# A mixture-of-experts block on one core: the down-matrix loads move to the scalar engine's DMA queue

## The diff under test

The sync engine's loop keeps the four gate/up chunks and their waits, and loses the two down chunks. The scalar engine now asks for both down chunks of the first expert once the output projection is done (`wo_t`), and for both of expert e + 1 when expert e's last down matmul is done (`yd_t`), ahead of its copy of that expert's result. Before, the first of them was asked for as soon as down chunk 0 had been used, half a down phase earlier. The expert loop of the scalar engine runs to the last but one, and the last expert stands behind it without loads. No matmul, copy or vector operation changes.

```diff
--- before.py
+++ after.py
@@ -456,21 +456,14 @@
 
             def sweep(p):
                 with sp.Fori(0, NE) as e:
-                    for i in range(RING):
+                    for i in range(MRING):
                         slot, full, _ = chunk_slot(i)
-                        if i in (3, 5):
-                            sp.wait_ge((gu_t, yd_t)[i // 5], e + (p * NE + 1))
+                        if i == 3:
+                            sp.wait_ge(gu_t, e + (p * NE + 1))
                         else:
-                            sp.wait_ge(used, e * 4 + (p * NE * 4 + min(i, 3) + 1))
-                        if i >= MRING and isinstance(p, int):
-                            sp.wait_ge(wo_t, 16)
-                        if i < 4:
-                            src = w_gu[0, bass.ds(e, 1), i * 256:(i + 1) * 256, :].rearrange("o (p k) n -> p (o k n)", p=P)
-                            dst = slot
-                        else:
-                            src = w_dn[0, bass.ds(e, 1), (i - 4) * 512:(i - 3) * 512, :].rearrange("o (p k) n -> p (o k n)", p=P)
-                            dst = slot
-                        sp.dma_start(dst, src).then_inc(full, 16)
+                            sp.wait_ge(used, e * 4 + (p * NE * 4 + i + 1))
+                        src = w_gu[0, bass.ds(e, 1), i * 256:(i + 1) * 256, :].rearrange("o (p k) n -> p (o k n)", p=P)
+                        sp.dma_start(slot, src).then_inc(full, 16)
 
             sweeps(sp, sweep, MOST)
             for t in range(2):
@@ -1105,9 +1098,19 @@
                 if k < 14:
                     high_halves(NPJ + k + 2)
 
+            def down_chunks(e):
+
+                for i in range(MRING, RING):
+                    slot, full, _ = chunk_slot(i)
+                    src = w_dn[0, bass.ds(e, 1), (i - 4) * 512:(i - 3) * 512, :].rearrange("o (p k) n -> p (o k n)", p=P)
+                    act.dma_start(slot, src).then_inc(full, 16)
+
             spare = reg_r[:, 2 * D:3 * D]
             table_for(ACT.Sqrt)
             for t in range(2):
+                if t == 1:
+                    act.wait_ge(wo_t, 16)
+                    down_chunks(0)
                 act.wait_ge(h_v, 2 * t + 2)
                 a.activation(spare, x_rows[:, t, :], ACT.Square, accum_out=ssx[:, t:t + 1]).then_inc(ssx_a, 1)
                 act.wait_ge(ssx_v, 4 + t)
@@ -1132,7 +1135,8 @@
             def sweep(p):
                 act.wait_ge(gath_t, p * (NE + 1) + 1)
                 copy(xg, bk[3][:, :].rearrange("p (k s) -> p k s", k=KC)).then_inc(xg_a, 1)
-                with act.Fori(0, NE) as e:
+
+                def one_expert(e):
                     act.wait_ge(clip_v, e * 4 + (p * NE * 4 + 1))
                     a.activation(sigS, gateS, ACT.Sigmoid, scale=ALPHA).then_inc(sig_a, 1)
                     act.wait_ge(pg_t, e + (p * NE + 2))
@@ -1140,7 +1144,15 @@
                     act.wait_ge(gath_t, e + (p * (NE + 1) + 2))
                     copy(xg, bk[3][:, :].rearrange("p (k s) -> p k s", k=KC)).then_inc(xg_a, 1)
                     act.wait_ge(yd_t, e + (p * NE + 2))
+
+                if not isinstance(p, int):
+                    down_chunks(0)
+                with act.Fori(0, NE - 1) as e:
+                    one_expert(e)
+                    down_chunks(e + 1)
                     copy(yS, bk[2][:, :]).then_inc(ys_a, 1)
+                one_expert(NE - 1)
+                copy(yS, bk[2][:, :]).then_inc(ys_a, 1)
 
             sweeps(act, sweep, MOST)
             table_for(ACT.Sqrt)
```

## What the kernel has to compute

```python
def expert_block(args):
    xb, e = args
    hgu = xb @ w_gate_up[e] + b_gate_up[e]
    gate, up = jnp.split(hgu, 2, axis=-1)
    gate = jnp.minimum(gate, SWIGLU_LIMIT)
    up = jnp.clip(up, -SWIGLU_LIMIT, SWIGLU_LIMIT)
    act = gate * jax.nn.sigmoid(SWIGLU_ALPHA * gate)
    return ((up + 1.0) * act) @ w_down[e] + b_down[e]
...
y = y_buf[dest].reshape(n, TOP_K, d)
return jnp.einsum('nk,nkd->nd', gates.astype(t.dtype), y)
```

## Where the time went without the edit

| | before |
|---|---|
| time of the profiled execution | 1245.13 us |
| its span | 1243.3 us |
| TensorE (PE) busy | 1141.2 us, 92% |
| VectorE / ScalarE busy | 348.9 / 228.3 us |
| sync engine's queue: bytes, share of 16 DMA engines | 438.70 MB, 85.0% of the span |
| gate/up chunks: count, size, issue to landing | 128 of 2048 KB, 25.5 us |
| down chunks: count, size, issue to landing | 64 of 2048 KB, 24.0 us |
| mean granted TensorE clock | 0.992 of full speed |

### One profiled run, no edit

One profiled execution on the slowest core, in us unless ns is written; L12 is line 12 of the kernel. 1 busy time (PEld: TensorE's weight loads), 2 busy tenths in 40 slices (PEclk: granted clock), 3 DMA queues, 4 the chain that ended last, 5 costly groups with the idle time before them and its releaser, 6 DMA issues.

```text
span 1243.3 us, 18063 instructions
## 1 busy us (share of the span) xinstructions
PE 1141.2 (92%) x7253; PEld 540.9 (44%) x7253; DVE 348.9 (28%) x823; ACT 228.3 (18%) x435; POOL 109.6 (9%) x106
## 2 busy tenths in 40 slices
PE   5989989999999999999999998999999999999996
PEld 5878867886333333333333333333333333333332
DVE  5886672656111211111111111112111111111112
ACT  4564444554000100000000000000000000000002
POOL 3232223571000000000000000000000000000000
PEclk9899999999999999999999999999999999999999
DMA  9234224446999999999999999999999999999995
GB/s 301 80 136 136 73 93 158 158 180 244 374 429 430 428 430 427 429 430 428 429 428 429 429 429 429 429 427 429 429 428 430 426 429 429 428 430 427 429 428 212
DMA packets 46208, 439.64 MB, mean 354 GB/s; under 512 B 6962, under 2 KB 7044, under 8 KB 21604
## 3 DMA queue, kind: packets, MB, share of 16 engines
q1 hardware_dynamic: 45904, 438.70, 85.0%
q0 software_dynamic: 144, 0.52, 0.1%
q10 hardware_dynamic: 132, 0.04, 0.0%
HBM read 438.20 MB, written 1.05 MB: 353 GB/s over the span
## 4 chain that ended last, share of the span: by engine, by line
DMA 54%; PE 36%; DVE 5%; issue 2%; ACT 2%; POOL 1%; SPq 0%; ACTq 0%; DVEq 0%; POOLq 0%
DMA ring<-in_w_gate_up_dram 53%; PE bank L877 14%; PE bank L580 8%; PE bank L582 4%; PE bank L941 3%; PE bank L869 1%; PE bank L648 1%; PE bank L711 1%; DVE reg_c L1243 1%; DVE reg_x L1338 1%; DVE wl L1204 1%; PE bank L809 1%; PE bank L895 0%; PE bank L860 0%; PE bank L660 0%
## 5 line engine op out<-in xcount | busy, mean ns | idle before, releaser
L877 PE MATMUL bank<-ring,reg_s 128*64 128x512 f32 x2048 | 464.8, 598 | 51.5 <-DMA ring<-in_w_gate_up_dram 48.4
L877 PEld LDWEIGHTS bank<-ring,reg_s 128*64 128x64 f32 x2048 | 136.8, 136 | 375.1 <-issue 237.1
L941 PE MATMUL bank<-last_slots,reg_s 128*64 128x512 f32 x1024 | 226.8, 595 | 0.0
L1532 DVE TENSOR_SCALAR reg_a<-bank 128x512 f32<-128x512 f32 x32 | 22.1, 692 | 723.3 <-PE bank L877 723.3
L941 PEld LDWEIGHTS bank<-last_slots,reg_s 128*64 128x64 f32 x1024 | 70.4, 136 | 133.6 <-issue 118.5
L1137 ACT ACTIVATE reg_a<-reg_a 128x512 f32<-128x512 f32 x32 | 20.1, 629 | 558.7 <-DVE reg_a L1532 558.7
L580 PE MATMUL bank<-uh,wh 128*128 128x272 f32 (+1 forms) x352 | 107.5, 305 | 7.9 <-DVE wl L1204 7.9
L956 ACT ACTIVATE reg_s<-bank 128x512 f32<-128x512 f32 (+8 forms) x113 | 55.9, 495 | 317.6 <-PE bank L941 213.8
L582 PE MATMUL bank<-uh,wl 128*128 128x272 f32 (+1 forms) x352 | 102.9, 292 | 0.0
L580 PE MATMUL bank<-ul,wh 128*128 128x272 f32 (+1 forms) x352 | 102.6, 292 | 0.0
L517 POOL TENSOR_TENSOR wl<-ring,wh 128x512 fp32r<-128x512 f32 x60 | 83.4, 1392 | 123.4 <-ACT wh L956 123.3
(11 more groups left out here) (251 smaller groups left out, 748.1 us busy)
## 6 DMA issues: line engine op xcount, KB each, us to landing
ring<-in_w_gate_up_dram SPq DMA_DIRECT2D x128, 2048.0 KB, 25.5
last_slots<-in_w_down_dram SPq DMA_DIRECT2D x64, 2048.0 KB, 24.0
ring<-in_w_in_dram SPq DMA_DIRECT2D x11, 2048.0 KB, 7.9
ring<-in_w_out_dram SPq DMA_DIRECT2D x4, 2048.0 KB, 8.1
reg_x<-in_x_dram SPq DMA_DIRECT2D x2, 512.0 KB, 3.9
reg_x<-in_x_dram SPq DMA_DIRECT2D x1, 1024.0 KB, 11.9
out_dram<-reg_c SPq DMA_DIRECT2D x2, 512.0 KB, 2.6
reg_c<-in_ffn_norm_w_dram SPq DMA_DIRECT2D x1, 512.0 KB, 10.0
```

Source lines behind the costliest of these rows:

```text
L877: last = mm(bk[up][half * SLOTS:(half + 1) * SLOTS, :], xg[:, k, :], w[:, k % 2, up * D + half * 512:up * D + (half + 1) * 512], start=Fal ...
L941: last = mm(bk[2][half * SLOTS:(half + 1) * SLOTS, :], actT[:, j, i - 4, :], w[:, j, half * 512:(half + 1) * 512], start=(i == 4 and j == ...
L1532: v.tensor_scalar(by_hidden_tile(gateS), hidden_rows(bk[0][:, :]), LIMIT, None, ALU.min).then_inc(clip_v, 1)
```

## Expected

It took the weight stream at 429 GB/s to bound the experts' stage; a 2.6 us hole at the start plus 7.5 us at the end, about 10 us, gave 1255.5 us, range 1247 to 1265.

## Timing with the edit

Run time went up by 0.54%.

With the change the kernel takes 1253.46 us (median of 6 runs, 1249.22 to 1255.53), against 1245.94 us before (6 runs). The ratio is 1.0054, 95% interval 1.0036 to 1.0072: slower. Timed again beside the experiments, the changed kernel took 1254.11 us against 1246.27, ratio 1.0059 (1.0037 to 1.0080).

The account below looks back on a forecast made before the run.

Parts of the forecast that it names:

- the weight stream bound the experts' stage: Experts' stage: DMA engines move about 429 GB/s without a break, 29.4 us per later expert against 26.8 us of TensorE.
- strongest counter-case: Some 28 stream-bound experts: two queues move 2% more, 0.6 us each, 16 us, time 1239 us; chance of faster 0.10.
- the down chunks share the engines half and half: Later experts: down chunks split the DMA engines equally with gate/up chunks needed first; about 1.6 down chunks come early.
- TensorE wait at gate/up chunk 3: Later experts: TensorE waits at the gate/up chunk that starts 15.9 us into the expert; no size given for the wait.
- a hole of 2.6 us in the first refill: Expert 0: gate/up refills end about 332 us, both down chunks wait for 334.6, leaving the DMA stream about 2.6 us empty.
- the stream end 7 to 8 us earlier in the last expert: Last expert: last chunk in by about 18 us instead of 25.9, same TensorE work behind; 7.5 us of the sum.
- the scalar engine's two issues hide behind gate/up chunk 0: Scalar engine: its issues of the two down chunks overlap the first gate/up chunk; no cost was put on them.
- The sum: Whole kernel: 2.6 us of hole at the start plus 7.5 us at the end, about 10 us slower.
- the loss arise in the first and the last expert: Two ends of the experts' stage: the change removes no byte and acts there only, pushing the end out about 10 us.

## Afterwards

### Why the prediction was right, and where one term was too large

The main cause: with the down chunks in a queue of their own, the DMA engines serve both queues half and half (51.6% and 49.0% of them in a stretch of 20 us). Down chunks, needed last in an expert, arrive early and hold their slots (18.6 us after they were asked for, by the median, where TensorE needs them some 24 us after, in the profile after) while gate/up chunks, needed first, arrive late. TensorE then lags the stream by more: when the last expert starts, 16.9 us of stream are left to come with two queues, 23.5 before. That lag stands at the end as time with idle DMA engines. With two queues the experts' stage took 929.5 us against 923.4 before. With the same late asks in one queue it took 924.5, and the whole kernel 1246.43 us against 1246.27. So the split into two queues costs 5.0 of the 6.0 us, the late ask 1.0. Four profiles of kernels with two queues, two of them with some experts put back in one queue, had a stage of 929.5 us each. A second queue fed by another engine than ScalarE was not run.

Point by point:

- The prediction had the weight stream bound the experts' stage, and two queues move the same 429 GB/s: right. Both kernels move 429 GB/s from 400 to 1200 us, and nothing shows of its strongest counter-case, in which two queues move 2% more. The Trainium skill, page "DMA: Bandwidth & Descriptors", section "Issuing engines are not separate DMA queues", says in its own terms that a DMA runs on the same 16 engines whichever engine started it; the trace agrees.
- It had the down chunks share the engines half and half with the gate/up chunks, and TensorE wait at gate/up chunk 3: right. The shares were 51.6% and 49.0%; the wait there was 2.66 us in a long expert, 1.24 before. The same page of the Trainium skill, section "Queues, rings and completion order", has each DMA engine take turns between the queues that have work, packet by packet; the trace's 51.6% and 49.0% agree.
- It had a hole of 2.6 us in the first refill, since the down chunks are asked for only at the end of expert 0: right in kind, 2.0 us by the windows. With the late ask in one queue it was there too, 2.2 us; with down chunk 0 asked for early in two queues it was gone.
- It had the stream end 7 to 8 us earlier in the last expert (25.9 us into it before, about 18 after), with the same work behind: this term was too large. The time from the end of the stream to the end of the last down matmul grew from 6.0 to 10.1 us, by 4.1. I took the moment at which TensorE needs the last chunk for the end of the old stream. The windows have the end 23.5 us into the expert before (1225.2 less 1201.7) and 16.9 after (1225.3 less 1208.4), 6.6 us earlier. And the last expert no longer takes 29.4 us but 27.0, since it waits for nothing, which takes 2.4 us off.
- It had the scalar engine's two issues hide behind gate/up chunk 0: right. The issues for the last expert took until 1209.5 us, ScalarE's copy of the result was done at 1210.1, and the combine that reads it started at 1212.97. In all experts but the last the combine waited for no copy.
- The sum was 10 us for the whole kernel. The stage grew by 2.0 + 4.1, which is 6.1 (measured 6.0), the medians by 7.5. The time of 1253.5 us lies 2 us below the 1255.5 that I gave, within the range. That it lies so near is in part luck, since the stage alone, which is all that the sum was made of, grew by 6.0 and not by 10. What the medians have above the stage, 1.5 us, is not explained: the mixer ahead of it, whose matmuls the change doesn't touch, ended at 305.9 us in one profile of the changed kernel and at 310.1 in another, so single profiles can't say.
- It had the loss arise in the first and the last expert. That needs a correction: the end is only where the lag shows. It isn't the last expert that is slow. With only the last expert's down chunks put behind its gate/up chunks in one queue, the stage stayed at 929.5 us. With the last six so, two of them ran at 26.8 us, the time behind the stream shrank to 5.1 us and the stage to 924.7. With the first eight so and the rest split, expert 8 took 39.1 us and the stage was 929.5 again. The lag is a state. It is entered once the chunks loaded ahead are used up: with the change expert 7 started 196.3 us behind expert 0, 7.1 us more than before, and with the switch at expert 8 one expert took the whole loss. It costs once and not per expert, and two experts in order were enough to leave it.

### What to carry to other kernels

With the DMA engines already full, the second queue brought no bytes here; it only gave away the order in which they come. Keep loads that are used in a fixed order in one queue in that order, and use a second queue for what may overtake. The late request cost little, 1.0 us here, since other requests kept the engines busy nearly all the time; a request that arrives early and takes half the rate from what is needed next cost five times that. To find a loss of this kind, look at how long the compute engine works on after the stream of loads has ended, since the rates in the middle look the same.

### What the runs showed of the hardware that I had not expected

With split queues the experts don't settle at an even period. Long and short ones follow each other, 31.2 and 27.5 us in the profile after, 33.3 and 26.8 with down chunk 0 asked for early, around the same mean.

After such a wait TensorE's granted clock fell for a moment. Behind the 2.66 us wait that ended at 723.65 us the 16 matmuls of a chunk took 5.12 us instead of 3.65 (windows of the kernel after, columns as above, the third from the end is the clock):

```profile
720.00:723.00 3.00, 0.99 (x6) 0.11 (x2) 0.00 (x0) 0.00 (x0) 0.00 (x0) 1.00 1.03 437
723.00:724.00 1.00, 0.35 (x2) 0.29 (x4) 0.00 (x0) 0.00 (x0) 0.00 (x0) 0.62 0.92 393
724.00:725.00 1.00, 1.00 (x4) 0.24 (x2) 0.00 (x0) 0.00 (x0) 0.00 (x0) 0.50 1.00 426
725.00:726.00 1.00, 1.00 (x4) 0.24 (x2) 0.00 (x0) 0.00 (x0) 0.00 (x0) 0.50 1.08 459
726.00:727.00 1.00, 1.00 (x6) 0.35 (x4) 0.00 (x0) 0.00 (x0) 0.00 (x0) 0.68 0.88 377
727.00:728.00 1.00, 1.00 (x8) 0.31 (x6) 0.79 (x2) 0.17 (x1) 0.00 (x0) 1.00 1.04 442
```

Half speed, 1.2 GHz, lasted some 3 us, and then it was back at 2.4 GHz. That makes a long expert longer. That it isn't where the 6 us went is argued, not shown by a run: the stream sets the mean, and in the profile after the last expert's matmuls took their full-clock times.

The start of the experts' stage moved between 305.9 and 312.6 us over eight profiles of kernels whose mixer computes the same, with a granted clock of 0.91 to 1.00 over the first 60 us. Effects of 1 or 2 us on the whole kernel can't be read from one profile; I took the stage by itself for that reason. Whether the kernels with two queues have a later start on the average stays open: those six started at 305.9 to 312.6 us, the two with one queue at 305.9 and 307.7.
